# The input comes feature-major from the host, and each stage's inputs are loaded a stage earlier

## The chip, the cores and the metric

The kernel runs on the 8 cores of one Trainium2 chip. There is no exchange between the cores: each core gets the prompt up to the end of its own 512 frames, padded at the front to 4096 frames, runs the whole recurrence over it, and gives out only what belongs to its own 512 frames and its own running stream of 16 frames. The metric is the device time of the slowest core in microseconds (us).

## The reference, cut to what matters

One layer: RMSNorm, one input projection, gated DeltaNet for group A (with a causal convolution of width 4 ahead of it), chunk-band attention for group B, an output projection, and a gated embedding. The change touches the norm and the place of the loads.

```python
def rms_norm(x, g):
    y = xf * lax.rsqrt(jnp.mean(xf * xf, axis=-1, keepdims=True) + EPS)
    return (y * g).astype(x.dtype)

xn = rms_norm(h, ln_g)
proj = xn @ w_in          # 4112 columns: q/k/v of A, decay and beta, z_A, q/k/v/z of B
conv = silu(sum(xcat[:, j:j + t] * conv_w[j] for j in range(4)))
o_a = gated_delta(...);  o_b = band_attention(...)
h = h + concat(A, B) @ w_out
h = h + sigmoid(h @ w_gate) * rms_norm(p @ w_ple_proj, ple_norm_g)
```

TensorE contracts over the partitions, so `xn @ w_in` needs x with the features on the partitions. The mean of the squares runs over the features as well.

## The kernel before

Five stages follow one another, with a barrier of all engines between them; each frees its SBUF and its semaphores at its end (`Phase.end`, L40).

**project_a** (L102) is the first and has the change's core. It runs over 16 blocks of 256 frames (2 tiles of 128), and a 17th short tile of 16 sample frames. A block computes 8 groups of 128 output channels (the last two blocks 12) with 24 matmuls each: 8 feature chunks times three products of a high and a low part (`matmul3`, L73; each float32 operand is split into a high and a low part of type float32r). For a tile of x, ScalarE (ACT) squares it and adds up over the row in the same instruction (`square`, L571), GpSimd (POOL) makes the factor (`norm`, L509 and L511), ACT scales x (`scale`, L576), TensorE (PE) transposes it in 8 pieces into the PSUM tile `psT` (`transposes`, L718), ACT copies the high part out (`split_hi`, L586), and VectorE (DVE) takes the low part (`split_lo`, L801). `psT` holds one tile, so a tile's transposes wait for `lo_ok` of the tile before. After each group ACT takes the newest tap out of PSUM (L685), DVE adds three taps (L810), and ACT applies SiLU two groups later (L600). PSUM has four buffers for groups, so PE can be at most four groups ahead of the taps.

The order of the work is written out by hand. A block has 8 positions (`POS`), one per group; the tables `x_steps`, `gate_steps` and `solve_steps` say at which position of which block each engine does what, and every engine walks the same table in its own order (`walk`). On DVE a step's entries of `x_steps` come ahead of the group's taps; on PE and ACT they come behind the group. Every second block from the fourth on DVE also solves a small triangular system: 30 rounds of two instructions (L822 and L825, both with two operands in SBUF) between the taps, from position 4 of one block to position 2 of the next, then L873 and L877. Keys times keys (L749) and the gates' product stand between PE's groups.

**project_b_delta** (L965) holds the second half of the projection and the recurrence. Its SyncE (SP) queue walks over 64 chunks. **sample_step** (L1926) is one step of the own stream; **attend** (L2353) the band attention for four tiles; **combine** (L2761) output projection and gate for five tiles. Each of these three begins with its own loads in SP's queue: the taps of the sample convolution (L2033), keys and values (L2035 on), halo, bias, and first weights in attend (L2451 to L2468), and gain, mixed rows, x, p and weights in combine (L2861 and L2848).

## Time and profile before

| | us |
|---|---|
| median of 3 runs | 1588.39 (1583.76 to 1595.52) |
| the profiled execution | 1587.07 |
| its span on the slowest core, core 5 | 1585.3 |
| the other cores' spans | 1561.7 to 1585.1 |

| stage, core 5 | from, us | to, us |
|---|---|---|
| project_a | 0 | 636 |
| project_b_delta | 644 | 1210 |
| sample_step | 1213 | 1270 |
| attend | 1273 | 1421 |
| combine | 1424 | 1585 |

Busy over the span: PE 84%, DVE 51%, ACT 42%, POOL 21%. The 1.8 us between the time and the span lie ahead of the first and behind the last instruction. A busy share is a mean over stages with different limits, so the stages are read one by one. In the profile PEclk is the granted share of TensorE's full clock, "idle before" is the idle time of the engine just ahead of a group of instructions, and the releaser behind the arrow is what ended it.

### The profile page before, as it was taken

What the parts mean: (1) busy time and instruction counts of PE and PEld (TensorE: products, weight loads), DVE (VectorE), ACT (ScalarE), POOL (GpSimd) and SP (SyncE); (2) the same over time, 40 slices, a digit from 0 to 9 for tenths busy, and PEclk for the clock granted to TensorE, in tenths of its full rate; (3) what the DMA queues carried; (4) which work ended last, traced back from release to release, by engine and by line L of the source; (5) the groups of instructions that cost most, each with busy time, mean ns of one, the idle gap of its engine ahead of it and who ended that gap; (6) DMA issues with size and microseconds to landing.
All of it is one profiled execution on the core that took longest, in us unless ns stands there. A gap on an engine that the chain in (4) does not pass through costs nothing. (4 is left out here: it accounts for less than half of the span.)

```text
span 1585.3 us, 32422 instructions; the slowest of 8 cores (1561.7 to 1585.3 us)
## 1 busy us (share of the span) xinstructions
PE 1337.5 (84%) x13097; PEld 1124.0 (71%) x13097; DVE 815.5 (51%) x1754; ACT 672.8 (42%) x1227; POOL 335.9 (21%) x495
## 2 busy tenths in 40 slices
PE   4799898889899999369998899896893639977997
PEld 3799887888898999246776677674782415656886
DVE  3445869596968684144763466322441203554232
ACT  4668676757575745133222332322331113443211
POOL 4412221212122111114343321112353100000000
PEclk9899999999887889568999999987975557898998
DMA  7233274554758662873449776968502271216110
GB/s 176 68 109 86 82 97 75 91 88 78 90 142 112 175 85 62 207 207 88 136 140 162 228 201 183 155 191 203 142 9 45 67 218 38 74 52 231 57 44 15
DMA packets 260459, 186.69 MB, mean 118 GB/s; under 512 B 189733, under 2 KB 221605, under 8 KB 255958
## 3 DMA queue, kind: packets, MB, share of 16 engines
q1 hardware_dynamic: 247270, 159.11, 43.1%
q10 hardware_dynamic: 13040, 25.50, 7.1%
q8 instruction: 104, 1.70, 0.5%
q14 instruction: 45, 0.37, 0.1%
HBM read 132.51 MB, written 54.21 MB: 118 GB/s over the span
## 5 line engine op out<-in xcount | busy, mean ns | idle before, releaser
L75 PE MATMUL a_psG<-a_xT_hi,a_w_hi 128*128 128x260 f32 (+1 forms) x1088 | 330.5, 304 | 10.2 <-DVE a_xT_lo L801 8.3
L76 PE MATMUL a_psG<-a_xT_lo,a_w_hi 128*128 128x260 f32 (+1 forms) x1088 | 320.1, 294 | 0.0
L77 PE MATMUL a_psG<-a_xT_hi,a_w_lo 128*128 128x260 f32 (+1 forms) x1088 | 320.1, 294 | 0.0
L810 DVE SCALAR_TENSOR_TENSOR a_act<-a_psG,a_taps,a_act 128x256 f32<-128x256 f32 x408 | 195.2, 480 | 149.3 <-ACT a_act L685 142.5
L75 PEld LDWEIGHTS a_psG<-a_xT_hi,a_w_hi 128*128 128x128 f32 x1088 | 220.2, 202 | 17.1 <-DVE a_xT_lo L801 8.7
L76 PEld LDWEIGHTS a_psG<-a_xT_lo,a_w_hi 128*128 128x128 f32 x1088 | 220.8, 203 | 0.0
L77 PEld LDWEIGHTS a_psG<-a_xT_hi,a_w_lo 128*128 128x128 f32 x1088 | 220.1, 202 | 0.0
L1468 ACT ACTIVATE d_vn<-d_psC 64x256 f32<-64x256 f32 x128 | 48.2, 378 | 312.1 <-PE d_psC L1674 298.8
L1707 PE MATMUL d_psX<-b_w_hi,b_xT_hi 128*128 128x512 f32 (+1 forms) x264 | 112.9, 428 | 2.8 <-DVE b_rows L1830 2.8
L1707 PE MATMUL d_psX<-b_w_lo,b_xT_hi 128*128 128x512 f32 (+1 forms) x264 | 113.0, 428 | 0.0
L1707 PE MATMUL d_psX<-b_w_hi,b_xT_lo 128*128 128x512 f32 (+1 forms) x264 | 112.8, 427 | 0.0
L1345 POOL TENSOR_TENSOR d_sgt<-d_S,d_gt 128x128 f32<-128x128 f32 x128 | 49.0, 403 | 239.3 <-DVE d_S L1790 238.9
L685 ACT ACTIVATE a_act<-a_psG,a_taps 128x256 f32<-128x256 f32 x136 | 63.0, 463 | 80.0 <-PE a_psG L77 79.9
L1674 PEld LDWEIGHTS d_psC<-d_r,d_UT 64*64 64x64 f32 x1024 | 71.5, 147 | 27.8 <-issue 19.3
L1790 DVE TENSOR_TENSOR d_S<-d_sgt,d_psC 128x128 f32<-128x128 f32 x128 | 33.1, 285 | 104.7 <-PE d_psC L1683 77.6
L822 DVE TENSOR_TENSOR a_term<-a_U,a_near 128x30 f32<-128x30 f32 (+9 forms) x180 | 84.2, 468 | 3.3
L718 PE MATMUL a_psT<-a_ident,a_x 128*128 128x128 f32 (+1 forms) x264 | 41.3, 308 | 52.3 <-DVE a_xT_lo L801 33.0
L1650 PE MATMUL d_psC<-d_S,d_Kd 64*64 64x64 f32 x1024 | 49.6, 244 | 41.8 <-DVE d_S L1790 41.8
L1650 PEld LDWEIGHTS d_psC<-d_S,d_Kd 64*64 64x64 f32 x1024 | 40.1, 151 | 63.1 <-DVE d_S L1790 50.0
L1674 PE MATMUL d_psC<-d_r,d_UT 64*64 64x64 f32 x1024 | 80.2, 234 | 5.4 <-DVE d_r L1780 5.4
L1780 DVE TENSOR_TENSOR d_r<-d_vt,d_psC 64x256 f32<-64x256 f32 x128 | 49.1, 416 | 53.3 <-PE d_psC L1650 52.9
L718 PEld LDWEIGHTS a_psT<-a_ident,a_x 128*128 128x128 f32 (+1 forms) x264 | 34.1, 159 | 55.7 <-issue 46.2
(381 smaller groups left out, 2704.9 us busy)
## 6 DMA issues: line engine op xcount, KB each, us to landing
d_conv_T<-qkvB SPq DMA_DIRECT2D x16, 1024.0 KB, 6.8
a_x<-in_x_prompt ACTq DMA_DIRECT2D x28, 512.0 KB, 3.9
qkvB<-a_act SPq DMA_DIRECT2D x14, 1024.0 KB, 4.5
b_xT_hi<-xT SPq DMA_DIRECT2D x24, 512.0 KB, 4.5
b_xT_lo<-xT SPq DMA_DIRECT2D x24, 512.0 KB, 5.4
b_stage<-in_w_in ACTq DMA_DIRECT2D x40, 256.0 KB, 4.8
d_krow<-krow SPq DMA_DIRECT2D x32, 256.0 KB, 8.0
rows_b<-b_rows SPq DMA_DIRECT2D x28, 256.0 KB, 3.8
```

The lines of the kernel that those rows point to most:

```text
L75: nc.tensor.matmul(out, x_hi, w_hi, start=first, stop=False)
L76: nc.tensor.matmul(out, x_hi, w_lo, start=False, stop=False)
L77: return nc.tensor.matmul(out, x_lo, w_hi, start=False, stop=last)
L685: e.activation(act[b % 2][:, g, :], product_place(n, XN)[:, EDGE:], ACT.Copy, scale=taps[:, HALO, g:g + 1]).then_inc(newest, 1)
L718: last = nc.tensor.transpose(psT[:, k * n:(k + 1) * n], x_raw[t % 2][0:n, k * P:(k + 1) * P], ident[0:n, 0:n])
L810: v.scalar_tensor_tensor(out, product_place(n, XN)[:, first:first + N], taps[:, tap, g:g + 1], out, ALU.mult, ALU.add).then_inc(conv, 1)
L822: v.tensor_tensor(t, U[:, 0:j, j:j + 1].to_broadcast([P, j, length]), nears[n][:, j + 1:, j].unsqueeze(1).to_broadcast([P, j, length]), AL ...
L1345: g.tensor_tensor(sgt[:, two, :], S[n % 2][:, two, :], gt[:, n, two].unsqueeze(2).to_broadcast([P, 2, C]), ALU.mult)\
L1650: last = nc.tensor.matmul(psS[x][c, e, p - 2 * x, :], Kd[t % 2][rows_e, p, c], S[n % 2][rows_e, p, :], start=True, stop=True)
L1674: last = nc.tensor.matmul(psV[x][c, to], UT[t // 2 % UBUFS][c, t % 2, e * PAIRS + p, :], r[c, at], start=True, stop=True)
L1707: last = nc.tensor.matmul(psX[0:m, u % BANKS, :], x, w, start=at % PRODUCTS == 0, stop=at % PRODUCTS == PRODUCTS - 1)
L1780: v.tensor_tensor(heads(r[c, at]), heads(vt[t % 2][c, at]), psS[x][c], ALU.subtract).then_inc(v_r, 1)
```

## The change

The host passes x a second time, feature-major: for each tile of 128 frames a block of 128 feature partitions by 8 feature chunks by 128 frames. project_a loads this; the token-major x is still used by combine. The transposes go, and the norm is made in another way: ACT squares the tile (no sum), DVE adds the squares of the 8 chunks (`sum_squares`, a reduction whose 8 inputs lie 512 bytes apart), PE adds over the partitions with one matmul of one column (`total`), DVE makes mean plus epsilon out of PSUM (`mean_square`), POOL makes the factor and puts it on a diagonal (`norm`), PE spreads it over all partitions with a matmul of ones by the diagonal (`spread_rstd`), ACT copies it to SBUF (`take_rstd`), and POOL scales the whole tile in SBUF (`scale`). `split_hi` and `split_lo` read the scaled tile in SBUF. The load of a tile moves from `split_hi` to a position of its own (2 and 6).

The loads of three stages move a stage forward: sample_step's into the delta stage's SP queue (behind a wait for the last projection product, since they use the place of a weight buffer), attend's and its first four weights into the start of sample_step's SP queue, and combine's first mixed tile, x and two p tiles to the end of attend's queue.

```diff
-        squares = ph.sb("a_squares", [P, D], mybir.dt.bfloat16)
+        squares = ph.sb("a_squares", [P, KT, P])
+        sums, diag, all_ones, all_rstd = (ph.sb(f"a_{k}", [P, P]) for k in ("sums", "diag", "all_ones", "all_rstd"))
...
-        psT = ph.ps("a_psT", [P, KT * P])
+        psN = ph.ps("a_psN", [P, 512])
+        psN_total, psN_rstd = psN[:, 2 * P:2 * P + 1], psN[:, 0:P]
...
-            even = (("square", 3), ("scale", 4), ("transposes", 7), ("hi", POS), ("lo", POS + 1), ("spill", POS + 3))
-            odd = (("square", 6), ("scale", POS), ("transposes", POS + 3), ("hi", POS + 4), ("lo", POS + 5), ("spill", POS + 7))
+            even = (("load", 2), ("square", 4), ("sum", 4), ("total", 5), ("norm", 5), ("spread", 6), ("scale", 6), ("hi", POS), ("lo", POS + 1),
+                    ("spill", POS + 3))
+            odd = (("load", 6), ("square", POS), ("sum", POS), ("total", POS + 1), ("norm", POS + 1), ("spread", POS + 2), ("scale", POS + 2),
+                   ("hi", POS + 4), ("lo", POS + 5), ("spill", POS + 7))
...
-                    sp.wait_ge(xT_ps, t - 1)
-                sp.dma_start(x_raw[t % 2][:, :], d.x_p[t * P:(t + 1) * P, :]).then_inc(x_in[t % 2], 16)
+                    sp.wait_ge(lo_ok, t - 1)
+                sp.dma_start(x_raw[t % 2][:, :, :], d.xT_p[t]).then_inc(x_in[t % 2], 16)
...
-                pool.wait_ge(ssq_ok, t + 1)
-                pool.tensor_scalar(var[0:n, a:a + 1], ssq[0:n, a:a + 1], 1.0 / D, EPS, ALU.mult, ALU.add).then_inc(var_ok, 1)
                 pool.wait_ge(var_ok, t + 1)
                 pool.tensor_tensor(rstd[0:n, a:a + 1], var[0:n, a:a + 1], neg_half[0:n, a:a + 1], ALU.pow).then_inc(rstd_ok, 1)
+                pool.wait_ge(rstd_ok, t + 1)
+                if t:
+                    pool.wait_ge(spread, t)
+                pool.tensor_scalar(diag[0:n, 0:n], ident[0:n, 0:n], rstd[0:n, a:a + 1], None, ALU.mult).then_inc(diag_ok, 1)
+
+            def scale(t):
+                n = rows_of(t)
+                x = x_raw[t % 2][:, :, 0:n]
+                pool.wait_ge(taken, t + 1)
+                pool.tensor_tensor(x, x, all_rstd[:, 0:n].unsqueeze(1).to_broadcast([P, KT, n]), ALU.mult).then_inc(scaled, 1)
...
+            def load(t):
+                e.wait_ge(lo_ok, t - 1)
+                e.dma_start(x_raw[t % 2][:, :, 0:rows_of(t)], d.xT_p[t] if t != SAMPLE else d.xT_s).then_inc(x_in[t % 2], 16)
+
             def square(t):
                 n = rows_of(t)
                 e.wait_ge(x_in[t % 2], 16 * (t // 2 + 1))
                 if t:
-                    e.wait_ge(ssq_ok, t)
-                e.activation(squares[0:n, :], x_raw[t % 2][0:n, :], ACT.Square, accum_out=ssq[0:n, t % 2:t % 2 + 1]).then_inc(ssq_ok, 1)
-
-            def scale(t):
-                n = rows_of(t)
-                e.wait_ge(rstd_ok, t + 1)
-                e.activation(x_raw[t % 2][0:n, :], x_raw[t % 2][0:n, :], ACT.Copy, scale=rstd[0:n, t % 2:t % 2 + 1]).then_inc(scaled, 1)
+                    e.wait_ge(summed, t)
+                e.activation(squares[:, :, 0:n], x_raw[t % 2][:, :, 0:n], ACT.Square).then_inc(squared, 1)
+
+            def take_rstd(t):
+                e.wait_ge(spread, t + 1)
+                if t:
+                    e.wait_ge(scaled, t)
+                e.activation(all_rstd[:, 0:rows_of(t)], psN_rstd[:, 0:rows_of(t)], ACT.Copy).then_inc(taken, 1)
 
             def split_hi(t):
                 hi, n, b = split_place(t)[0], rows_of(t), min(t // 2, BLOCKS - 1)
-                e.wait_ge(xT_ps, t + 1)
+                e.wait_ge(scaled, t + 1)
                 if b >= 2:
                     e.wait_ge(grp_ok, DONE[b - 2])
                     e.wait_ge(edges, 2 * b)
                 if t - 4 >= FIRST_SPILL and t != SAMPLE:
                     e.wait_ge(spilled[t % 4], 32 * ((t - FIRST_SPILL) // 4))
-                e.activation(hi, psT[:, 0:KT * n].rearrange("p (k n) -> p k n", k=KT), ACT.Copy).then_inc(hi_ok, 1)
-                if 4 <= t + 2 < TILES:
-                    there = d.x_p[(t + 2) * P:(t + 3) * P, :] if t + 2 != SAMPLE else d.x_s
-                    e.dma_start(x_raw[t % 2][0:rows_of(t + 2), :], there).then_inc(x_in[t % 2], 16)
+                e.activation(hi, x_raw[t % 2][:, :, 0:n], ACT.Copy).then_inc(hi_ok, 1)
...
+            def total(t):
+                n = rows_of(t)
+                pe.wait_ge(summed, t + 1)
                 if t:
-                    pe.wait_ge(lo_ok, t)
+                    pe.wait_ge(scaled, t)
+                nc.tensor.matmul(psN_total[0:n, :], sums[:, 0:n], all_ones[:, 0:1], start=True, stop=True).then_inc(total_ok, 1)
+
+            def spread_rstd(t):
                 n = rows_of(t)
-                for k in range(KT):
-                    last = nc.tensor.transpose(psT[:, k * n:(k + 1) * n], x_raw[t % 2][0:n, k * P:(k + 1) * P], ident[0:n, 0:n])
-                last.then_inc(xT_ps, 1)
+                pe.wait_ge(diag_ok, t + 1)
+                nc.tensor.matmul(psN_rstd[:, 0:n], all_ones[0:n, :], diag[0:n, 0:n], start=True, stop=True).then_inc(spread, 1)
...
-                v.tensor_tensor(lo, psT[:, 0:KT * n].rearrange("p (k n) -> p k n", k=KT), hi.bitcast(F32), ALU.subtract).then_inc(lo_ok, 1)
+                v.tensor_tensor(lo, x_raw[t % 2][:, :, 0:n], hi.bitcast(F32), ALU.subtract).then_inc(lo_ok, 1)
+
+            def sum_squares(t):
+                n = rows_of(t)
+                v.wait_ge(squared, t + 1)
+                if t:
+                    v.wait_ge(total_ok, t)
+                v.tensor_reduce(sums[:, 0:n], squares[:, :, 0:n].rearrange("p k n -> p n k"), AX.X, ALU.add).then_inc(summed, 1)
+
+            def mean_square(t):
+                n, a = rows_of(t), t % 2
+                v.wait_ge(total_ok, t + 1)
+                v.tensor_scalar(var[0:n, a:a + 1], psN_total[0:n, :], 1.0 / D, EPS, ALU.mult, ALU.add).then_inc(var_ok, 1)
...
+                if n == OWN_AT + 3:
+                    sp.wait_ge(prod, len(units))
+                    sample_in.load(nc, sp, d, s)
...
-            with nc.allow_non_contiguous_dma(reason="a few rows of three and sixteen, once"):
-                sp.dma_start(xs[:, :, HALO:], d.raw_s[:, :, HALO:]).then_inc(raw_in, 16)
-                sp.dma_start(xs[:, :, 0:HALO], d.state_convT.rearrange("(g p) t -> p g t", p=P)).then_inc(raw_in, 16)
-                for j in range(TAPS):
...
+            attend_in.load(nc, sp, d, s)
...
+        halo = d.rows_b[s.SEQ - s.OWN - s.BAND:s.SEQ - s.OWN]
+        for x, at in ((self.halo_k, 2 * W), (self.V[:, 0:HT, :], 3 * W)):
+            sp.dma_start(x[:, :, :], halo[:, at:at + W].rearrange("(k p) c -> p k c", p=P)).then_inc(self.halo_in, 16)
+        sp.dma_start(self.absent_raw[:, :], d.absent).then_inc(self.absent_in, 16)
+        self.load_tile(sp, d, s, 0)
+        with nc.allow_non_contiguous_dma(reason="one bias per head, once"):
+            sp.dma_start(self.far[:, :], d.rel[:, s.NREL - 1].partition_broadcast(P)).then_inc(self.consts, 16)
+            for e in range(2):
+                sp.dma_start(self.q_gain[e * C:(e + 1) * C, :], d.q_g.rearrange("(c o) -> c o", o=1)).then_inc(self.gain_in, 16)
+        sp.dma_start(self.bias[:, :, self.KEYS - 2 * P:], d.near_bias).then_inc(self.consts, 16)
+        self.load_tile(sp, d, s, 1)
+        for k in range(4):
+            load_weight(sp, k, self.stages, d.w_out[k * P:(k + 1) * P, :], self.mix_w.w_in, self.mix_w.lo_ok)
...
+            sp.dma_start(combine_in.x[:, :], d.x_own[0:P, :]).then_inc(combine_in.x_in, 16)
+            for t in range(2):
+                sp.dma_start(combine_in.p[t][:, :], d.p_p[t * P:(t + 1) * P, :]).then_inc(combine_in.p_in[t], 16)
+            sp.wait_ge(stored[0], 32)
+            sp.dma_start(combine_in.mixed[:, :], d.mixed[FIRST:FIRST + P, :]).then_inc(combine_in.m_in[0], 16)
...
-            for t in range(2):
-                a = Tile(t, t, 0, 2)
-                load_m(a)
-                if t == 0:
-                    load_x(a)
-                load_p(a)
+            load_m(Tile(1, 1, 0, 2))
+            sp.dma_start(gain[:, :], d.ple_g.partition_broadcast(P)).then_inc(consts, 16)
...
+        a["in_xT_prompt"] = np.ascontiguousarray(a["in_x_prompt"][0].reshape(-1, P, s.D // P, P).transpose(0, 3, 2, 1))
```

## Rows read from the trace of the kernel before

**Rows 1.** Stretches of core 5 (start:end, length, busy per engine, PEclk, DMA share, GB/s).
```profile
80.00:633.00 553.00, 515.53 (x4591) 492.18 (x4590) 402.03 (x893) 366.01 (x642) 117.17 (x171) 0.91 0.53 98
```

**Rows 2.** Stretches inside the first stage, same view and columns.
```profile
93.00:101.00 8.00, 8.00 (x69) 8.00 (x68) 5.06 (x10) 7.94 (x12) 3.66 (x5) 1.00 0.27 67
...
101.40:132.10 30.70, 30.70 (x299) 29.58 (x298) 15.56 (x32) 20.52 (x37) 6.18 (x12) 1.00 0.37 102
...
164.30:205.00 40.70, 34.45 (x297) 32.48 (x297) 38.71 (x87) 23.46 (x43) 7.50 (x12) 0.92 0.45 85
...
160.40:211.00 50.60, 43.14 (x366) 40.73 (x365) 48.01 (x110) 30.71 (x54) 8.88 (x15) 0.90 0.56 80
```

**Rows 3.** Waits of PE, 80 to 633 us: total, times, longest.
```profile
PE a_psT L718 <- DVE a_xT_lo L801: 29.9, 14, 4.5
```

**Rows 4.** Groups by line, 80 to 600 us: busy, mean ns, idle before, releaser.
```profile
L718 PE MATMUL a_psT<-a_ident,a_x 128*128 128x128 f32 x216 | 31.7, 296 | 29.9 <-DVE a_xT_lo L801 29.9
...
L571 ACT ACTIVATE a_squares<-a_x 128x1024 bf16<-128x1024 f32 x27 | 28.2, 1046 | 6.5 <-DMA a_x<-in_x_prompt 6.5
...
L877 DVE TENSOR_TENSOR a_near<-a_decay,a_scalars 64x1024 f32<-64x1024 f32 x6 | 14.2, 2361 | 0.2
...
L873 DVE TENSOR_TENSOR a_decay<-a_U,a_betal 128x1024 f32<-128x1024 f32 x6 | 7.3, 1215 | 0.0
```

**Rows 5.** Groups by line over the whole span, same columns.
```profile
L1338 POOL TENSOR_TENSOR d_Kd<-d_conv_T,d_krow 128x512 f32<-128x512 f32 x32 | 42.2, 1320 | 0.1
...
L1824 DVE TENSOR_REDUCE b_head_ms<-b_head_sq 128x8 f32<-128x512 f32 x12 | 8.2, 682 | 14.7 <-ACT b_head_sq L1519 14.7
```

**Rows 6.** Timeline (start, length, engine, line): DVE and ACT around 160 to 212 us.
```profile
162.46 0.31 DVE L822 TENSOR_TENSOR a_term<-a_U,a_near 128x84 f32<-128x84 f32 x1
...
195.29 0.75 DVE L822 TENSOR_TENSOR a_term<-a_U,a_near 128x84 f32<-128x84 f32 x1
...
202.22 1.50 DVE L810 SCALAR_TENSOR_TENSOR a_act<-a_psG,a_taps,a_act 128x256 f32<-128x256 f32 x3
...
211.32 0.47 ACT L685 ACTIVATE a_act<-a_psG,a_taps 128x256 f32<-128x256 f32 x1
```

**Rows 7.** Timeline of POOL: the same small operation twice.
```profile
156.56 1.15 POOL L509 TENSOR_SCALAR a_var<-a_ssq 128x1 f32<-128x1 f32 x1 [3.94 <-ACT a_squares L571]
...
168.29 0.19 POOL L509 TENSOR_SCALAR a_var<-a_ssq 128x1 f32<-128x1 f32 x1 [3.02 <-ACT a_squares L571]
```

**Rows 8.** Timeline at the start of the sample stage, all engines.
```profile
1226.55 0.95 DVE L2248 TENSOR_TENSOR e_tap<-e_xs,e_taps 128x192 f32<-128x192 f32 x2 [22.59 <-DMA e_taps<-in_conv_w]
...
1231.10 1.00 PE L2119 MATMUL e_psA<-e_ident,g_rows 16*128 16x16 f32 x8 [29.15 <-DMA g_rows<-rows_b]
...
1241.49 1.73 PE L2144 MATMUL e_psA<-e_S,e_Z 128*128 128x64 f32 x7 [4.76 <-issue]
```

**Rows 9.** Timeline at the start of the attention stage.
```profile
1272.78 0.40 SPq L2451 DMA_DIRECT2D f_far<-in_rel_bias  x1
...
1286.96 1.09 PE L2674 MATMUL f_psR<-f_ident,f_halo_k 128*128 128x128 f32 x4 [21.79 <-DMA f_V<-rows_b]
...
1300.43 0.75 DVE L2695 TENSOR_SCALAR f_QT<-f_psR,f_q_gain 128x512 f32<-128x512 f32 x1
```

**Rows 10.** Timeline at the start of the combining stage.
```profile
1424.29 0.33 SPq L2861 DMA_DIRECT2D h_gain<-in_ple_norm_g  x1
...
1431.62 1.94 PE L2970 MATMUL h_psT<-h_ident,h_mixed 128*128 128x128 f32 x8 [11.97 <-DMA h_mixed<-mixed]
...
1460.41 1.22 DVE L94 TENSOR_TENSOR h_w_lo<-h_y,h_w_hi 128x1024 fp32r<-128x1024 f32 x1 [1.18 <-ACT h_w_hi L89]
```

**Rows 11.** Timeline of SyncE's DMA issues near the end of the delta stage.
```profile
1141.42 0.38 SPq L1313 DMA_DIRECT2D d_za<-rows_b  x1
...
1178.53 30.23 SPq L1316 DMA_DIRECT2D mixed<-d_out  x4
```

**Rows 12.** One line of the delta stage: shortest/median/longest ns, first and last start.
```profile
L1707 PE MATMUL d_psX<-b_w_hi,b_xT_lo x264: 387/397/774, 692.1 to 1124.1; 128*128 128x512 f32 x112, 128*16 128x512 f32 x20
```

More of the change, by code:

```diff
@@ L271, in put @@
                 x_steps[b, x].append((kind, t))
-        for t, steps in ((2, (("square", 0), ("scale", 1), ("transposes", 2), ("hi", 3), ("lo", 4))),
-                         (3, (("square", 2), ("scale", 3), ("transposes", 5), ("hi", 5), ("lo", 6)))):
+        for t, steps in ((2, (("square", 0), ("sum", 0), ("total", 1), ("norm", 1), ("spread", 2), ("scale", 2), ("hi", 3), ("lo", 4))),
+                         (3, (("square", 1), ("sum", 2), ("total", 3), ("norm", 3), ("spread", 4), ("scale", 4), ("hi", 5), ("lo", 6)))):
             for kind, x in steps:
@@ L547, in step @@
                     for kind, t in x_steps[b, x]:
-                        if kind == "square":
+                        if kind == "norm":
                             norm(t)
+                        elif kind == "scale":
+                            scale(t)
                         elif kind == "edge":
@@ L557, in _ @@
             norm(0)
+            scale(0)
             norm(1)
+            scale(1)
             for m in range(HALVES):
@@ L2361, in attend @@
+def attend(nc, d, s, mix_w, inp, combine_in):
     NT = s.OWN // P
```

267 lines of the change are left out of this document (152 added, 115 removed).

## The prediction

> **What bounds the kernel now.** I read the stages first, then PE's waits, then the first stage block by block, then the three starts of the later stages. From 80 to 633 us, the first stage, PE is busy 515.5 of 553.0 us and DVE 402.0 [rows 1]. By that alone PE bounds it, and its longest kind of wait is the one the change removes: 29.9 us in 14 waits of the transposes for the low part of the tile before [rows 3].
>
> The blocks say something else. A block without a solve is full of PE: 30.70 of 30.70 us, with DVE at 15.56. The block from 164.3 to 205.0 takes 10 us more, DVE is busy 38.71 of its 40.70 us, and PE idles 6. Around it stands a stretch from 160.4 to 211.0 in which DVE is busy 48.0 of 50.6 us [rows 2]. There the triangular solve runs between the taps, and DVE sets the pace; PE's waits for the low part are PE waiting for DVE. There are six such solves (L873 ran six times [rows 4]). So the first stage alternates: some 50 us of DVE, then some 24 us of PE.
>
> The later stages start late. sample_step begins at 1213; its convolution starts at 1226.55 and PE at 1231.10, both released by loads [rows 8]. attend issues its first load at 1272.78, PE starts at 1286.96 and the first scaled queries come at 1300.43 [rows 9]. combine issues at 1424.29 and its first transposes wait for a load until 1431.62 [rows 10].
>
> **The loads moved forward.** sample_step: with all inputs there, the convolution can start when POOL has cleared its tiles, about 2 us after the barrier (an estimate), at 1215.0 instead of 1226.55: 11.6 us. PE's transposes of keys then run during it. The product L2144 began at 1241.49, 4.8 us idle after the transposes, since its operand stood behind a gate path that was loaded late [rows 8]; this wait goes too, and some 3 us in which those transposes held up the convolved rows. I take 18, bounds 11 and 20. attend: PE needs its identity, two short POOL instructions, 0.7 us by my estimate, and starts at 1273.5 instead of 1286.96; the bias, ready late before, no longer holds the queries up (they came 3 us after their transposes were done), so 13.5 + 3.3 = 16.8, bounds 13 and 17. combine: 1431.62 to 1425.1 is 6.5; its first-tile product follows. Its weights were ready at 1461.6 [rows 10], some 8 us ahead of the product that needs them last, so they don't eat it: 6, bounds 4 and 6.6. Sum 41, bounds 28 and 44.
>
> What hides the moved issues: SP in the delta stage is free from 1141.4 to the first store of results at 1178.5 [rows 11], and the last projection product, which the new wait stands for, is at 1124.1 [rows 12], so sample_step's issues (under 30 us of SP) wait behind nothing and nothing is late behind them. The cover is gone if they last past 1178: then mixed rows are stored late, 1 us per us. attend's loads, 6.5 MB by the shapes in the code, stand ahead of sample_step's stores in SP's queue, but these come at the end of a stage of over 40 us. combine's mixed tile waits for an earlier store only. Each at nothing.
>
> **The new norm, by instruction, per tile** (33 tiles). PE: eight transposes go, 31.7 us over 27 tiles [rows 4], 1.17 each. Two float32 matmuls come: at the pace of the transposes 0.27, at 0.296 each one alone 0.6; I take 0.4. ACT: the scaling goes, a copy of 128 columns comes; ACT is no bound. POOL: the whole tile is scaled there, 1024 elements with two inputs; 512 take 1.32 [rows 5], so 2.5. DVE: the low part costs the same; a one-column instruction comes, 0.2 as on POOL [rows 7]; and the reduction. 512 adjacent elements take 0.682 [rows 5], so 1024 take 1.36: lower bound. Its inputs lie 512 bytes apart. L877 reads with a stride of 128 bytes and takes 2.361, L873 as many elements without it and takes 1.215 [rows 4]: factor 1.94, so 2.6. L877's is the nearest row, its access having the same form; I take 2.4, bounds 1.36 and 2.6.
>
> POOL's scaling also meets DVE. L822 on 84 elements takes 0.31 alone and 0.75 beside a POOL instruction [rows 6]; a 0.19 us POOL instruction takes 1.15 beside L869, which reads two SBUF operands [rows 7]. The solve's 60 instructions read two each. A 2.5 us scaling between them can cost DVE from 0 (POOL waits) to 2.5; in these rows the loss is under half a microsecond, on short partners. I take 1.2.
>
> The Trainium skill says more in "SBUF — State Buffer", section "SBUF: two separate sides": the port pair is an exclusive lock that the first holds for its whole instruction, against a DVE instruction with two SBUF inputs. By it the full 2.5 would be lost each time; the two rows just named fit it in kind.
>
> **Per solve (six of them).**
> (a) In the dense stretch stand two sums and two one-column instructions: 2 x 2.6 = 5.2.
> (b) Two scalings: 2 x 1.2 = 2.4.
> (c) A new order of waiting. PE ran up to four groups ahead of the taps, and at the end of the solve this lead paid: the taps of the block's fifth group began at 202.22 with the other three groups done, and the next block's first group ended at 211.32, when ACT takes it [rows 6]: 9.1 us. Now PE's one-column matmul at position 5 stands behind the sum that DVE does at position 4, so groups 7, 8 and the next first one start only behind it: 2.4 + 3 x 2.8 (69 matmuls in 8.0 us [rows 2]) + 1.1 for keys times keys and the new matmuls, my choice, = 11.9. Cost 2.8.
> (d) In the PE-bound block: two tiles' transposes, -2.3; one wait for the low part, 29.9 / 14, about half of which fall there, -1.1; the new matmuls, +0.8; and one wait that was not there: behind a group's end stand ACT's copy (0.47 [rows 6]), SiLU (the same), square (1.05 [rows 4]) and the sum, 4.3 in all, against 2.8 of the next group: +1.5. Sum -1.1.
> Together 9.3, six times: 56. The other blocks have some ten tiles at 0.4 + 1.5 - 1.17 = +0.7: 7. The very start is bound by the weights' loads; nothing. The first stage grows by 63.
>
> **Sum.** 63 - 41 = +22 on the profiled execution's 1587.1: 1609. The median of the runs lies 1.3 higher, so 1610.
>
> **Rivals.**
> 1. The full lock: (b) at 2.5 a time, 12 x 1.3 = +15.6 more: 1626. This is how the page named above would have it. For it the two rows in [rows 7]; against it that in most rows POOL slipped in without a trace. 0.15.
> 2. Cheap sums (faster): the reduction runs at the price of adjacent elements, POOL mostly waits. (a) 3.1, (b) 0, (c) 1.8, (d) -2.1 make 2.8 x 6 = 17; the ten others give 10 x (-0.3) = -3. 14 - 41 on 1588: 1561. It decides where the first stage grows by under 26, a solve by some 4 or less. With 1.2 of (b) it ends at 1575, which is "the same". 0.2, split evenly over the two.
> 3. The new wait does not bite (c = 0, no 1.5): PE's lead survives since the sums are done early. 1610 - 17 - 9 - 15 = 1569 if everything helps, 1584 if only these two. For it: ACT is relieved of 1.15 per tile and had held DVE up. 0.17.
> 4. The early loads don't pay: they collide or land late, and the stages still wait. +20 to +41: 1630 to 1650. Against it, the free SP queue. 0.08.
> The forecast itself, 0.4, has its own range 1596 to 1624: strided sums with 0 to 2.5 for the lock in part.
>
> The chances of the three outcomes (1% is what a measurement of this kernel tells from no change, so under 1572.5 and over 1604.3): slower 0.32 of the forecast's 0.4, 0.15, 0.08 and a little of rival 3: 0.57. The same: 0.08 + 0.1 + 0.07: 0.25. Faster: 0.1 + 0.08: 0.18. The range 1565 to 1638 leaves one in ten below and one above.
>
> **What will show it.** In the profile after: first stage, 636 us long before, about 700; the sum's mean near 2.4 (1.36 for rival 2); DVE busy close to all of a stretch of over 55 us per solve; PE's waits named for the sum in place of those for the low part; POOL's scaling near 2.5 and L822 rows of 2 us and more beside it if rival 1 holds. sample_step's first PE instruction within 2 us of the barrier, queries in attend near 1284 on the old scale, combine's first transposes 0.8 us behind the barrier. The forecast is wrong if the dense stretches don't grow, which would mean that DVE had room that its busy time doesn't show.

## The result, and the profile after

The changed kernel is slower: 1.0546 times the time before (95% interval 1.0479 to 1.0613), its profiled execution 1673.07 against 1587.07 us. That is 86 us more where 22 had been forecast, and above the upper end of the range. (Executions in which one die ran at a lower clock are left out of the ratio; they make the plain median 1705 us.)

The stages of core 5 say where it lies, and that half of the forecast held:

| stage, core 5 | before, us | after, us | forecast | found |
|---|---|---|---|---|
| project_a, to its last instruction | 636 | 763 | +63 | +127 |
| project_b_delta with both barriers | to 1213.0 | 1341.5 | 0 | +1 |
| sample_step, start to start | 59.8 | 38.9 | -18 | -20.9 |
| attend, start to start | 151.5 | 136.2 | -16.8 | -15.4 |
| combine, start to end | 161.0 | 154.7 | -6 | -6.3 |

The loads gave 42.6 us on this core where 41 had been expected. The timeline of the changed kernel at the three starts (start, length, engine, line), which answers to [rows 8 to 10]:

```profile
1341.65 0.74 DVE L2321 TENSOR_TENSOR e_tap<-i_xs,i_taps 128x192 f32<-128x192 f32 x2 [9.16 <-PEq L44]
...
1348.82 3.67 PE L2217 MATMUL e_psA<-i_S,e_Z 128*128 128x64 f32 x16
...
1380.36 0.54 SPq L2572 DMA_DIRECT2D out<-rows_b  x1
...
1383.86 1.08 PE L2781 MATMUL f_psR<-f_ident,f_halo_k 128*128 128x128 f32 x4 [11.52 <-POOL f_ones L2608]
...
1394.08 0.75 DVE L2802 TENSOR_SCALAR f_QT<-f_psR,f_q_gain 128x512 f32<-128x512 f32 x1 [10.50 <-PE f_psR L2695]
...
1516.51 0.32 SPq L2951 DMA_DIRECT2D h_mixed<-mixed  x1
...
1517.21 1.97 PE L3067 MATMUL h_psT<-h_ident,h_mixed 128*128 128x128 f32 x8 [6.00 <-POOL h_exponent L3005]
```

The convolution of the sample stage starts with the stage instead of 13.5 us behind it, the scaled queries of attend come 13.7 us behind its start instead of 27.7, combine's transposes 0.7 us instead of 7.3. In attend PE starts only after 3.5 us: the trace names POOL's memset of L2608 as what it waited for, not the identity alone. The forecast had given it 0.7.

The first stage is the other half. Below is the same stretch of four blocks (two pairs, 8 tiles; one solve falls into each pair) in both kernels: start and end, length, busy time of PE, PEld, DVE, ACT and POOL, PEclk, DMA share and GB/s. Before:

```profile
225.01:373.54 148.53, 132.48 (x1186) 125.58 (x1185) 116.52 (x262) 100.47 (x171) 33.50 (x48) 0.94 0.51 88
```

After:

```profile
283.82:468.27 184.45, 138.71 (x1153) 132.61 (x1153) 142.60 (x279) 93.75 (x163) 55.05 (x56) 0.84 0.36 71
```

Four blocks take 35.9 us more. DVE is busy 26 us more, but it does not fill the stretch (142.6 of 184.5). PE has fewer instructions and still is busy 6 us more: the granted clock fell from 0.94 to 0.84. What PE waits for stands in its waits, and beside them one of DVE (80 to 765 us: total, times, longest):

```profile
PE a_psN L741 <- DVE a_sums L838: 132.0, 27, 8.3
PE a_psN L746 <- POOL a_diag L519: 5.9, 6, 1.8
...
DVE a_sums L838 <- ACT a_squares L593: 80.7, 16, 6.0
```

The wait for the low part [rows 3] is gone, and in its place stands one more than four times as long in total. Worked out over the four blocks from the starts and idle times of PE's instructions: waits for the sum +43.8 and for the diagonal +1.6, waits for the low part -13.3 and for SiLU -2.3, the same 768 matmuls of the groups +9.5 (the clock), transposes -8.1, the two new matmuls +5.5. Sum +36.7, against 35.9 measured; what makes the 0.8 between them is not split further.

The growth is not in DVE's dense stretches alone. Cut into half blocks by the starts of ACT's taps (mean of the cores and of five pairs), the half with most of a solve's rounds went from 21.5 to 27.4 us, the next from 18.7 to 21.2, the one without any round from 22.8 to 26.6, and the last from 12.0 to 17.2.

The groups by line, 80 to 765 us:

```profile
L864 DVE TENSOR_TENSOR a_term<-a_U,a_near 128x30 f32<-128x30 f32 (+9 forms) x180 | 99.9, 555 | 3.3
L867 DVE TENSOR_TENSOR a_U<-a_U,a_term 128x30 f32<-128x30 f32 (+9 forms) x180 | 70.5, 392 | 4.7
L525 POOL TENSOR_TENSOR a_x<-a_x,a_all_rstd 128x1024 f32<-128x1024 f32 (+1 forms) x29 | 68.6, 2365 | 41.3 <-ACT a_all_rstd L599 41.2
L838 DVE TENSOR_REDUCE a_sums<-a_squares 128x128 f32<-128x1024 f32 (+1 forms) x28 | 51.3, 1833 | 80.9 <-ACT a_squares L593 80.7
...
L741 PE MATMUL a_psN<-a_all_ones,a_sums 128*128 128x1 f32 (+1 forms) x56 | 14.2, 323 | 132.0 <-DVE a_sums L838 132.0
L746 PE MATMUL a_psN<-a_diag,a_all_ones 128*128 128x128 f32 (+1 forms) x58 | 12.1, 290 | 5.9 <-POOL a_diag L519 5.9
```

The sum takes 1.83 us, not 2.4. The scaling takes 2.37 as estimated. The solve's two lines were 84.2 and 59.6 us before (80 to 636 us) for the same 180 instructions each:

```profile
L822 DVE TENSOR_TENSOR a_term<-a_U,a_near 128x30 f32<-128x30 f32 (+9 forms) x180 | 84.2, 468 | 3.3
L825 DVE TENSOR_TENSOR a_U<-a_U,a_term 128x30 f32<-128x30 f32 (+9 forms) x180 | 59.6, 331 | 4.7
```

### The profile page after: what moved, and what is told of

The parts are those of the page before. It is cut to its first block and busy times, and to the rows that moved or that the text cites. A ratio compares the mean times of both kernels' runs of the same rounds, so it can differ in the third digit from the quotient of the medians.

```text
span 1671.2 us, 32326 instructions; the slowest of 8 cores (1651.4 to 1671.2 us)
## 1 busy us (share of the span) xinstructions
PE 1345.4 (81%) x12965; PEld 1130.5 (68%) x12965; DVE 913.0 (55%) x1820; ACT 645.0 (39%) x1194; POOL 427.2 (26%) x529
## 5 line engine op out<-in xcount | busy, mean ns | idle before, releaser
L76 PE MATMUL a_psG<-a_xT_hi,a_w_hi 128*128 128x260 f32 (+1 forms) x1088 | 343.8, 316 | 8.4 <-DVE a_xT_lo L831 8.4
L78 PE MATMUL a_psG<-a_xT_hi,a_w_lo 128*128 128x260 f32 (+1 forms) x1088 | 332.0, 305 | 0.0
L77 PE MATMUL a_psG<-a_xT_lo,a_w_hi 128*128 128x260 f32 (+1 forms) x1088 | 332.0, 305 | 0.0
L76 PEld LDWEIGHTS a_psG<-a_xT_hi,a_w_hi 128*128 128x128 f32 x1088 | 231.7, 213 | 13.5 <-DVE a_xT_lo L831 8.7
L741 PE MATMUL a_psN<-a_all_ones,a_sums 128*128 128x1 f32 (+1 forms) x66 | 16.8, 324 | 164.9 <-DVE a_sums L838 156.8
L741 PEld LDWEIGHTS a_psN<-a_all_ones,a_sums 128*128 128x128 f32 (+1 forms) x66 | 14.1, 267 | 171.4 <-DVE a_sums L838 154.0
L515 POOL TENSOR_TENSOR a_rstd<-a_var,a_neg_half 128x1 f32<-128x1 f32 (+1 forms) x33 | 19.6, 594 | 397.2 <-DVE a_var L843 397.2
L838 DVE TENSOR_REDUCE a_sums<-a_squares 128x128 f32<-128x1024 f32 (+1 forms) x33 | 60.8, 1843 | 94.3 <-ACT a_squares L593 94.2
L864 DVE TENSOR_TENSOR a_term<-a_U,a_near 128x30 f32<-128x30 f32 (+9 forms) x180 | 99.9, 555 | 3.3
L525 POOL TENSOR_TENSOR a_x<-a_x,a_all_rstd 128x1024 f32<-128x1024 f32 (+1 forms) x33 | 78.0, 2364 | 45.9 <-ACT a_all_rstd L599 45.8
```

What stands on the lines that cost most here:

```text
L76: nc.tensor.matmul(out, x_hi, w_hi, start=first, stop=False)
L77: nc.tensor.matmul(out, x_hi, w_lo, start=False, stop=False)
L78: return nc.tensor.matmul(out, x_lo, w_hi, start=False, stop=last)
L525: pool.tensor_tensor(x, x, all_rstd[:, 0:n].unsqueeze(1).to_broadcast([P, KT, n]), ALU.mult).then_inc(scaled, 1)
L838: v.tensor_reduce(sums[:, 0:n], squares[:, :, 0:n].rearrange("p k n -> p n k"), AX.X, ALU.add).then_inc(summed, 1)
L864: v.tensor_tensor(t, U[:, 0:j, j:j + 1].to_broadcast([P, j, length]), nears[n][:, j + 1:, j].unsqueeze(1).to_broadcast([P, j, length]), AL ...
```

## The experiments

Each is compared by the end of its first stage, the last instruction of project_a in the trace, as a mean over the eight cores of one execution. Two executions with the same first stage (the loads alone) gave 634.9 and 635.6 and the kernel before 634.8, so differences of a few us can be read. The time of the one slowest core cannot give this: in the traces of free, late, column, column_v, bcast_v and pre_again two neighbouring cores had a granted clock of 0.78 to 0.82 in attend and combine and took 306 to 313 us there, the others 0.85 to 0.90 and 289 to 298. Kernels that cut a part of the norm leave something out, so their outputs are not the reference's; they show times only.

| kernel | first stage ends, mean, us | time |
|---|---|---|
| before | 634.8 | 1587.07 |
| after | 761.6 | 1673.07 |
| free: PE waits for no part of the norm | 710.9 | 1646.12 |
| late: one position more behind the sum | 748.8 | 1682.51 |
| short: POOL scales one chunk | 729.5 | 1646.21 |
| onechunk: DVE sums one chunk | 709.4 | 1634.49 |
| behind: sum behind the taps | 753.8 | 1674.35 |
| bare: free, onechunk and short together | 643.3 | 1557.88 |
| bare_behind | 628.0 | 1545.88 |
| pre: loads alone | 634.9 and 635.6 | 0.975 and 0.980 of before |
| one_transpose: pre, one of eight transposes | 624.1 | 1536.80 |
| column | 699.1 | 1.018 of before |
| column_v | 682.1 | 1.006 of before |
| bcast | 1171.6 | 1.308 of before |
| bcast_v | 1202.7 | 1.330 of before |

**The loads alone.** project_a of the kernel before, everything else of the changed one.

> The loads a stage earlier alone; the first stage is that of the kernel before, with token-major x and PE's transposes. If the two parts of the change add up, the later stages give back what they gave in the changed kernel (sample stage 59.8 to 38.9 us, attend and combine together 312.5 to 290.8 us: 42.6 us) and the first stage stays at 636 us: 1587 - 43 = 1545, ratio 0.973. Rival: part of the gain of the later stages came from the slower first stage (a cooler chip, a higher granted clock later): then 1560 or more.

Ratio 0.9749 (0.9687 to 0.9812), median 1548.72. Over the eight cores the sample stage gave 20.6 us on the mean, attend and combine 18.0; in the changed kernel it was 19.9 and 18.5. The rival falls: nothing of the gain came from the slower first stage. The loads were sent once more beside the last two kernels:

> The loads alone once more, beside the two kernels with one-column matmuls on one chip: 1547. If the feature-major tile can pay at all in this form, one of the two is below it; by theory W+D neither is.

Ratio 0.9799 (0.9725 to 0.9872), median 1556.32, 9 us over the 1547 expected. In its trace the sample stage gave 20.5 us again, but attend and combine only 13.0, for its two cores at the lower clock. This is the version that beats both kernels.

**The waits.** PE's two matmuls read constants, so neither waits for the norm. What keeps the buffers apart stays: PE's total waits for POOL's scaling and DVE's mean of the tile before; the total has a PSUM tile of its own, and the sum and the diagonal no longer wait for PE, which does not read them.

```diff
-                pe.wait_ge(summed, t + 1)
-                nc.tensor.matmul(psN_total[0:n, :], sums[:, 0:n], all_ones[:, 0:1], ...)
+                nc.tensor.matmul(psN_total[0:n, :], all_ones[:, 0:n], all_ones[:, 0:1], ...)
...
-                pe.wait_ge(diag_ok, t + 1)
-                nc.tensor.matmul(psN_rstd[:, 0:n], all_ones[0:n, :], diag[0:n, 0:n], ...)
+                nc.tensor.matmul(psN_rstd[:, 0:n], all_ones[0:n, :], ident[0:n, 0:n], ...)
```

> The changed kernel, but PE's two small matmuls of the norm read constants (ones and the identity) and so wait neither for DVE's sum nor for POOL's diagonal; every instruction is still there, and DVE, POOL and ACT do the same work as before on their own operands. The factor that scales x is then wrong. Theory W (waits): the loss is PE's wait at the position behind the sum, which ties PE to DVE's place in its own order, and the lower clock after each wait. Then 22 us of waits per pair of blocks go; what stays is DVE's dense stretch, 50.6 + 2 x 1.88 for the sums + 0.3 + 2 x 2.1 beside POOL's scaling = 59, and some 21 us bound by PE: 80 instead of 92 us a pair, six pairs 73 us, others 8: about 1592. Theory D (work): DVE's and POOL's added work is the loss and the waits only show it; then the pair stays near 90 and the time above 1655.

The stage ended 51 us earlier. The time fell by 27 and the mean span of the cores by 40; the slowest core is one of the two at the lower clock. Neither theory holds alone: W had 81, D under 18. PE's longest waits in this kernel, 80 to 700 us:

```profile
PE a_psG L76 <- DVE a_act L847: 48.1, 19, 3.9
PE a_psK L773 <- ACT a_act L618: 33.7, 6, 5.6
PE a_psG L76 <- DVE a_xT_lo L828: 10.0, 10, 2.2
```

The 138 us of waits for the norm are gone and these 92 stand there (107 with the short ones): PE now waits for a free buffer of its groups, that is for the taps, and for SiLU. So DVE's order is slower than PE even with no wait for the norm, and its added work counts beside the waits. And a wait of PE is not worth its length: 138 us of them went, 51 came back.

**One position more for the total.**

```diff
-            even = (... ("sum", 4), ("total", 5), ("norm", 5), ("spread", 6), ("scale", 6), ...
-            odd = (... ("sum", POS), ("total", POS + 1), ("norm", POS + 1), ("spread", POS + 2), ("scale", POS + 2),
+            even = (... ("sum", 4), ("total", 6), ("norm", 6), ("spread", 7), ("scale", 7), ...
+            odd = (... ("sum", POS), ("total", POS + 2), ("norm", POS + 2), ("spread", POS + 3), ("scale", POS + 3),
```

> The changed kernel with PE's one-column matmul, and all that follows it up to the scaling, one position later (two positions behind the sum instead of one); nothing else. Theory W: each of the three long waits of a pair (8.3, 6.2 and 6.0 us) gets up to one group of PE's, 2.9 us, shorter, the short one (1.25) goes, and a little of the clock comes back: 10 us a pair, 60 in six, so 1605 to 1620. Theory D: DVE has the same work, so the waits come back elsewhere: 1660 to 1673.

The first stage ended 13 us earlier, not 60. The one execution's time rose by 9 while the mean span of the cores fell by 8 (the slowest is again one of the two at the lower clock). PE's waits, 80 to 700 us:

```profile
PE a_psN L746 <- POOL a_diag L519: 97.3, 28, 6.9
PE a_psN L741 <- DVE a_sums L838: 27.3, 7, 5.2
```

The wait moved to the next hop. The diagonal needs the mean that DVE makes at position 6, and PE's spread stands at 7. The chain crosses from DVE to PE and back twice per tile, and at each crossing that is one position wide PE waits until DVE's backlog is worked off. Theory D's step, that the waits come back elsewhere, is what the trace shows. Whether they are as long for DVE's work or because the second crossing too is only one position wide, this run does not tell apart.

**POOL's scaling.**

```diff
-                x = x_raw[t % 2][:, :, 0:n]
+                x = x_raw[t % 2][:, 0:1, 0:n]
```

> The changed kernel, POOL's scaling cut to the first of the eight feature chunks (0.3 us instead of 2.4; the other seven stay unscaled, so the output is not the reference's). It takes away POOL's long instruction beside DVE's solve. In the changed kernel one L864 of each solve tile took 2.5 to 2.6 us beside the scaling where its neighbours take 0.5. If the shared port is held for the whole scaling, these rows fall back to 0.5, and as two of the four waits of a pair stand behind that stretch of DVE's, 4.2 us a pair come back: 25 us, about 1647. If only a small part was due to it (the 1.2 a time of the prediction): 12 to 15 us. If the waits are set by other chains: under 5 us.

32 us in the stage, somewhat more than the full port had promised. The cut also makes POOL's own step 2 us shorter, but that was on nobody's way: in the changed kernel one instruction waited for the scaled tile in the whole stage, ACT's high part, for 1.1 us. PE's wait for the sum fell from 132.0 to 101.3 us instead, nearly as much as the stage. The trace of the changed kernel shows the hold as it happens:

```profile
198.31 2.38 POOL L525 TENSOR_TENSOR a_x<-a_x,a_all_rstd 128x1024 f32<-128x1024 f32 x1 [1.38 <-ACT a_all_rstd L599]
198.38 2.62 DVE L864 TENSOR_TENSOR a_term<-a_U,a_near 128x168 f32<-128x168 f32 x1
...
201.40 0.50 DVE L864 TENSOR_TENSOR a_term<-a_U,a_near 128x184 f32<-128x184 f32 x1
```

The DVE instruction that begins 0.07 us after the scaling ends 0.31 us after it; the next of its line, on more elements, takes 0.50. With the short scaling the two lines fall back nearly to what they were, and the gates' L874 wholly (15.9 to 6.1 us):

```profile
L864 DVE TENSOR_TENSOR a_term<-a_U,a_near 128x30 f32<-128x30 f32 (+9 forms) x180 | 87.3, 485 | 3.3
L867 DVE TENSOR_TENSOR a_U<-a_U,a_term 128x30 f32<-128x30 f32 (+9 forms) x180 | 61.5, 342 | 4.7
```

The Trainium skill's "SBUF — State Buffer", section "SBUF: two separate sides", calls the port pair an exclusive lock held for the whole instruction; the rows of 2.62 beside 2.38 and, at 226.35, of 2.52 beside 2.58 us agree.

**DVE's sum.** One chunk instead of eight, every wait kept.

```diff
-                v.tensor_reduce(sums[:, 0:n], squares[:, :, 0:n].rearrange("p k n -> p n k"), AX.X, ALU.add)
+                v.tensor_reduce(sums[:, 0:n], squares[:, 0:1, 0:n].rearrange("p k n -> p n k"), AX.X, ALU.add)
```

> The changed kernel, DVE's reduction cut to one of the eight chunks (the sum of squares then lacks seven eighths), so that it takes some 0.25 instead of 1.84 us; all waits stay. The waits have been shown to be worth 55 us of the first stage's 127 and POOL's scaling 31. Theory D (DVE's added work is the rest, because DVE's order sets PE's pace all along): each of 28 sums gives its 1.6 us back: 45 us, the first stage ends near 718, the time is near 1628. Theory W (only the sums that stand in DVE's dense stretch count, two of four): 6 x 2 x 1.6 = 19 us and 1654.

52 us in the stage for 28 x (1.83 - 0.28) = 43 us of DVE: theory D, and more. The sums count also where PE had filled its time before: in half blocks as above, the one without a round of the solve fell most, from 26.6 to 23.3 us, the others by 1.4, 0.4 and 1.7. PE's wait for the sum fell from 132.0 to 83.3 us: the sum stands in the new chain square, sum, total, for which PE waits. Part of what goes beyond the 43 is clock: a group took PE 3.31 us on the mean of the cores, idle time taken out, against 3.40, some 12 us in 128 groups (an estimate).

**The sum behind the taps.**

```diff
                 if b < BLOCKS:
                     for tap in range(CONV):
                         convolve(b, g, tap)
...
+                for x in at:
+                    for kind, t in x_steps[b, x]:
+                        if kind == "sum":
+                            sum_squares(t)
```

> The changed kernel, but at its position DVE's sum stands behind the group's taps (and behind the solve's rounds between them) instead of ahead; same instructions. DVE waited 81 us in 16 waits for ACT's squares, with taps ready behind it in some of them. If this wait of DVE costs time (ahead of the taps it holds up SiLU and so ACT and PE), the stage gets shorter by 16 x 1.5 = 24 us or more: near 1648. If PE's wait for the sum is what counts, the sum comes 1.5 us (in the dense stretch about 3) later and PE waits so much longer at each: 28 x 1.5 = 42 us and more: near 1715. Both together may leave 1673.

The stage ended 8 us earlier and the time is the same. DVE's wait for the squares fell from 80.7 to 30.1 us and its wait for ACT's tap rose from 84.7 to 132.9 (both 80 to 765 us): the idle time was renamed. PE's wait for the sum stayed:

```profile
PE a_psN L741 <- DVE a_sums L838: 134.5, 27, 8.3
```

**Everything cut away.**

> The three cuts together: PE's two matmuls of the norm read constants, DVE's sum takes one chunk of eight, POOL scales one chunk of eight (factor, sum and scaling are then not the reference's). One by one they shortened the first stage of core 5 by 55, 49 and 31 us, 135 of the 127 by which it had grown. If they add up, the stage ends at 763 - 135 = 628 and the time is 1673 - 135 = 1538. If they overlap (each of them shortened the same stretches), it ends at 650 or later, 1560. If the stage without its norm is bound by PE alone, 636 less the 32 us of the transposes and the 30 of their waits: 575 and 1485.

643, 118 us less: the three cuts overlap by 17 (51 + 52 + 32 = 135). The case "bound by PE alone" is far off. Most of the norm's cost is gone here and so are the transposes, and the stage is still 8 us longer than before. What had become of the transposes was then the open question, and two kernels asked it:

```diff
-                for k in range(KT):
+                for k in ([KT - 1] if 4 <= t < SAMPLE else range(KT)):
                     last = nc.tensor.transpose(psT[:, k * n:(k + 1) * n], ...
```

> The loads a stage earlier with token-major x, and of the eight transposes of a tile only the last is made for tiles 4 to 31 (the other seven pieces of the operand keep what stood there, so the output is not the reference's). This takes 28 x 7 x 0.146 = 29 us off PE and nothing off DVE, ACT or POOL. If the transposes were on the path (as the credit in the prediction had it, some 3 us a block bound by PE), the first stage gets 20 to 29 us shorter than 638: near 615. If DVE's order sets the pace, it stays within 5 us of 638: that would also be why the kernel with all costs of the new norm cut away is no faster than the loads alone.

11 us for 29 us of PE's work: between the two. Part of the rest went into longer waits of PE for DVE and ACT. Core 5, first with all transposes (pre, 80 to 640 us), then with one (80 to 620):

```profile
PE a_psT L719 <- DVE a_xT_lo L802: 30.0, 14, 4.5
PE a_psK L750 <- ACT a_act L601: 5.7, 6, 1.2
```

```profile
PE a_psT L719 <- DVE a_xT_lo L802: 38.7, 17, 3.1
PE a_psK L750 <- ACT a_act L601: 11.6, 6, 1.9
```

So some six tenths of the transposes had been hidden behind the other engines' order. No run took away the waits for the low part by themselves.

> The kernel with the three cuts (642 us in the first stage), and DVE's one-chunk sum stands behind the group's taps instead of ahead of them. In it DVE waited 85 us in 15 waits for ACT's squares at that place. If this in-order wait eats what the transposes gave back (it holds the taps, and through SiLU and keys times keys PE), the stage falls to 615 to 625. If those waits only fill DVE's idle time, it stays at 642 within 5.

15 us, to 628: here the order of DVE cost twice the 8 us that it had in the full kernel. The one-chunk sum waits for ACT's square of the same position, which ACT writes only after PE's group and its tap, and the taps of the group stood behind it. Together the two runs account for the credit in size, though by two different kernels: seven of eight transposes were worth 11 us, and the place of the new sum took 15.

**The sum by PE.** DVE leaves the norm. A first form multiplies a tile of ones by the bf16 squares, so that the total stands on all partitions, and takes the power there.

```diff
+                for k in range(KT):
+                    last = nc.tensor.matmul(psN_total[:, 0:n], all_ones[:, :], squares[:, k, 0:n], start=k == 0, stop=k == KT - 1)
...
+                pool.tensor_tensor(all_rstd[:, 0:n], all_var[:, 0:n], all_half[:, 0:n], ALU.pow).then_inc(rstd_ok, 1)
```

> The changed kernel with another sum: ACT writes the squares in bf16, PE multiplies a 128x128 tile of ones (bf16) by the squares of the eight chunks, eight matmuls of 128 columns into one PSUM tile, so the total per frame stands on all partitions at once; ACT copies it out as a mean, POOL adds epsilon, takes the power over 128 columns and scales the tile as before. DVE has no part in the norm but the low part, and PE waits once per tile, for ACT's square of the position before. Theory W+D (PE pays where it meets DVE's order, and DVE pays for its added work): sum, mean and diagonal go, POOL's hold on the port stays (31 us by the run with the short scaling, some 10 more for the longer power), so the first stage is 636 + 41 - 27 (half of what the transposes and their waits took, 62) = 650 and the time 1560 (1550 to 1575). If PE's wait for ACT's square, which stands behind SiLU and so behind DVE's taps two groups back, is as bad as the old one: 1600 and more.

Ratio 1.308 (1.301 to 1.315). POOL's power over 128 columns, in the groups by line:

```profile
L514 POOL TENSOR_TENSOR a_all_rstd<-a_all_var,a_all_half 128x128 f32<-128x128 f32 (+1 forms) x31 | 628.9, 20288 | 2.6
```

and over one column in the changed kernel:

```profile
L515 POOL TENSOR_TENSOR a_rstd<-a_var,a_neg_half 128x1 f32<-128x1 f32 (+1 forms) x29 | 16.4, 567 | 386.3 <-DVE a_var L843 386.3
```

20.3 us against 0.57. The experiment says nothing of the sum, only of the power; so does its twin with DVE's scaling (ratio 1.330, 1.323 to 1.338):

> The kernel with the eight bf16 matmuls, and the tile is scaled by DVE (one instruction of 1.22 us, as the low part) one position later, instead of by POOL (2.4 us). If POOL's scaling costs DVE 1.4 us a tile by the shared port (39 us over 28 tiles by the rows of the solve and the gates), DVE's own 1.22 costs about as much in the sum but nothing is left of the long rows: first stage within 10 us of the run with POOL's scaling, the time 1550 to 1565. If the port is what sets the end, faster by 10 to 20 us than it; if DVE's in-order place is, slower by up to 15.

The second form keeps one column and the diagonal:

```diff
+                for k in range(KT):
+                    last = nc.tensor.matmul(psN_total[0:n, :], squares[:, k, 0:n], one_column[:, :], start=k == 0, stop=k == KT - 1)
...
+                e.activation(mean[0:n, a:a + 1], psN_total[0:n, :], ACT.Copy, scale=1.0 / D).then_inc(taken_mean, 1)
```

> The changed kernel with another sum: squares in bf16, PE adds them with eight matmuls of one column, ACT takes the mean out of PSUM, POOL adds epsilon, makes the factor of one column (0.57 us in the changed kernel; over 128 columns it took 20.3) and the diagonal, and scales as before. DVE has no part in the norm but the low part. PE waits for ACT's square and for POOL's diagonal, neither of which stands in DVE's order. Theory W+D: the sum (49 us) and most of the waits (55 us) come back, POOL's hold on the port stays: the first stage ends near 763 - 49 - 50 = 664, the time is 1574 (1560 to 1590). If PE's waits come back under another name (ACT's square stands behind SiLU, and so behind DVE's taps two positions back): 1600 to 1625.

> The kernel with the one-column matmuls, and DVE scales the tile itself (1.22 us) one position after the factor is there, instead of POOL (2.4 us). POOL's scaling cost DVE 39 us of busy time over 28 tiles and the stage 31; DVE's own scaling costs 34 us of busy time, but no row is held by the port. Within 10 us of the run with POOL's scaling if DVE's time is what counts; 20 faster if the port's hold falls in worse places than the scaling.

The first stage ends at 699 and 682; the ratios are 1.018 (1.011 to 1.025) and 1.006 (1.004 to 1.008). The column form missed what W+D gave (a stage of 664, a time of 1560 to 1590): its median is 1613.5 us, in the range of the rival, 1600 to 1625, by which PE's waits come back under another name. They did in part, 80 to 700 us:

```profile
PE a_psN L755 <- ACT a_squares L597: 55.6, 12, 6.4
PE a_psN L761 <- POOL a_diag L523: 19.5, 13, 2.2
```

75 us instead of 138, now for ACT and POOL. By the order in the code ACT's square stands behind SiLU, which stands behind DVE's taps of two groups before; so taking DVE out of the chain need not take PE out of DVE's order. That this is what made the 75 us was not tested by a run of its own. DVE's own scaling is 17 us better than POOL's, at 1.19 against 2.48 us each, as expected if the port's hold falls in worse places. Both stay above the loads alone.

## Why the prediction was wrong

- **The loads: right**, in sum (41 against 42.6 on core 5, 38 as a mean of the cores) and nearly by stage (20.9, 15.4 and 6.3 against 18, 16.8 and 6). The attend stage's 0.7 us for POOL was 3.5; the queries came 13.9 us earlier instead of 16.8, and PE's 2.8 us account for that.
- **(a), the sum: the instruction was overpriced and its reach was not seen.** 1.83 us instead of 2.4, a factor 1.35 over adjacent elements (1.36) and not 1.94. The row behind the 1.94 was itself not fixed: L877 took 2.36 us, and the same instruction took less in the changed kernel, for a reason that no run here shows:

```profile
L919 DVE TENSOR_TENSOR a_near<-a_decay,a_scalars 64x1024 f32<-64x1024 f32 x6 | 11.5, 1911 | 0.2
```

  But the forecast charged only the two sums of each dense stretch, 31 us; cut to one chunk, all 28 gave 52. In the blocks bound by PE it let the sum's work hide beside PE, while the same text put the sum in the chain that PE waits for. It had these blocks shrink by 1.1 us a pair; the half block without a round of the solve grew by 3.8.
- **(b), the port: 14 us forecast, 32 found.** The rival of the full lock had 30 and was right in size. The rows that the forecast judged by had shown it, read beside their partners:

```profile
156.44 1.23 DVE L869 TENSOR_TENSOR a_near<-a_near,a_betal 128x1024 f32<-128x1024 f32 x1
...
195.21 0.72 POOL L524 TENSOR_TENSOR a_u<-a_softplus,a_u 16x256 f32<-16x256 f32 x1
```

  The POOL instruction of 156.56 (1.15 us instead of 0.19) ends 0.04 us after DVE's L869, and the L822 of 195.29 (0.75 instead of 0.31) ends 0.11 us after POOL's L524. Each lasted as long as its partner. The loss was small since the partner was short, and the forecast took it for a partial hold. Part of (b) was in no term: POOL also met the gates' L874, once per block (before 406 ns on the mean, after 991).
- **(c) and the new wait in (d): 17 + 9 + 15 = 41 us forecast, 51 found.** The wait was named correctly and costed too simply: 2.8 us a solve behind the dense stretch, and elsewhere 1.5 us from the chain of one group. PE waited 4.9 us on the mean (132.0 in 27). The chain in one case of the four in a pair, DVE to ACT to DVE to PE:

```profile
182.87 1.63 DVE L911 TENSOR_TENSOR a_near<-a_near,a_betal 128x1024 f32<-128x1024 f32 x1
...
184.54 1.94 ACT L667 ACTIVATE a_U<-a_near 128x1024 f32<-128x1024 f32 x1 [2.66 <-DVE a_near L911]
...
187.30 1.04 ACT L609 ACTIVATE a_xT_hi<-a_x 128x1024 fp32r<-128x1024 f32 x1
188.25 1.04 ACT L593 ACTIVATE a_squares<-a_x 128x1024 f32<-128x1024 f32 x1
...
189.32 1.88 DVE L838 TENSOR_REDUCE a_sums<-a_squares 128x128 f32<-128x1024 f32 x1 [4.82 <-ACT a_squares L593]
...
191.25 0.58 PE L741 MATMUL a_psN<-a_all_ones,a_sums 128*128 128x1 f32 x2 [8.24 <-DVE a_sums L838]
```

  ACT reaches the square behind the start of the solve (L667), which waits for DVE, and behind the high part of the other tile. PE stands 8.24 us, and no engine is full in that time. The sum in the forecast had counted the instructions of the chain and not what is queued ahead of the square on ACT.
- **The clock was in no term.** The same stretch, cut at the wait (columns as above): ahead of it, the wait, behind it, and the next group.

```profile
177.30:182.90 5.60, 5.60 (x48) 5.50 (x46) 2.61 (x5) 4.52 (x8) 5.28 (x7) 1.00 0.24 42
183.10:191.20 8.10, 0.00 (x0) 0.00 (x0) 3.28 (x3) 6.60 (x9) 0.32 (x1) 0.74 0.00 0
191.80:197.00 5.20, 5.20 (x25) 5.20 (x25) 5.10 (x15) 1.29 (x2) 1.87 (x3) 0.50 0.01 2
197.30:200.20 2.90, 2.90 (x26) 2.86 (x24) 2.80 (x4) 0.93 (x3) 1.89 (x1) 1.00 0.58 154
```

  PE was granted the full 2.4 GHz and idled; within the wait, at 187.0, the clock fell to 1.2 GHz, the next group ran at it (24 matmuls in 5.3 instead of 3.1 us), and from 197.2 on PE had the full clock again. Behind the short wait of 1.25 us the group at 168.66 began at the full clock, which fell 1.2 us later (granted clock 0.64 over the group); it took 4.4 us. Over the stage (starts of the matmuls, idle time taken out) a group costs 3.40 us against 3.19, 27 us in some 128 groups (an estimate); in the run without waits for the norm it is 3.34, so most of this did not come back with the waits.
- **The credits: 23 us forecast, none found.** The transposes and half of their waits were booked in full wherever PE filled a block, less 0.4 us a tile for the two new matmuls. The transposes were worth 11 us of 29 (one_transpose), the new matmuls took 0.7 us a tile (5.5 us over 8 tiles), and the in-order place of the sum took up 15 (bare against bare_behind).

Put together: 52 + 32 + 51, less an overlap of 17, makes 118, and the cut-down kernel's 8 over before makes the 127. This is a division of the measured growth and no independent check of it. The first stage's direction was right, and the costs that the forecast named were at work; each of the three was too small (31, 14 and 41 against 52, 32 and 51) and the credit too large (23 against none), all in the same direction, and the range did not allow for that. Two steps were wrong and not only mis-sized: that the sum and the transposes count in full or not at all by which engine fills a block, and that the port is held only in part. What stays open is how the 118 divide where the cuts overlap, and how much of each is clock.

## What to carry to other kernels

The length of a new wait of the leading engine is set by what is queued ahead of the awaited instruction on every engine in its chain, at the place in the table where it stands, and not by the chain's own instructions; an engine that runs four groups ahead loses that lead at each crossing one position wide. What the wait costs is less than its length when another engine would have set the pace without it: here 51 of 138 us. An engine that is full in its blocks may still be led by another: test by cutting its work before you book a credit for it. Two independent parts of a change, in different stages, should be tried apart: here one gained some 40 us and the other lost 127.

## What of the hardware was not expected

- POOL's power grows almost with the elements: 20.3 us for 128 columns, 0.57 for one.
- A POOL instruction with two SBUF operands of 2.4 us stops a DVE instruction with two SBUF operands until it ends (2.62 us instead of 0.5). DVE's time grew by some 39 us over the stage (solve lines 99.9 + 70.5 against 84.2 + 59.6, the gates' L874 15.9 against 6.1, and some 2.5 in the solve's set-up), and 34 of them went with the long scaling.
- DVE's reduction over inputs 512 bytes apart took 1.83 us for 1024 elements, nearer to adjacent ones than the strided product of [rows 4].
- One strided DVE instruction (64x1024 float32) took 2.36 us in the kernel before and 1.91 in the changed one, six times each, with the same code; the cause is open.
- After a wait of PE of only 1.25 us the granted clock fell to a half too, 1.2 us into the next group.
